# Query sums of squares laid out in rows, and their roots turned to tokens by one transposition

## Chip, cores and metric

The kernel runs on one core of a Trainium2 chip. The metric is the time of one execution on the device, in microseconds (us); lower is better. The engines are PE (TensorE), DVE (VectorE), ACT (ScalarE), POOL (GpSimd) and SP (which issues the weight loads). PSUM is used as four tiles of 128x1024 floats.

## The reference, cut to what matters

The reference is a gated block with four recurrent branches and an FFN, followed by two attention layers on 1024 tokens. The change touches the attention layers alone. There every query and key head is normalised over its own channels before the scores are taken:

```python
def rmsnorm_2(x, g):
    xf = x.astype(jnp.float32)
    y = xf * lax.rsqrt(jnp.mean(xf * xf, axis=-1, keepdims=True) + RMS_EPS)
    return (y * g.astype(jnp.float32)).astype(x.dtype)
...
    qb = rmsnorm_2(qb.reshape(B, S, H_B, D_HEAD), gq_b)
...
    qc = rmsnorm_2(q, gq_c)
...
    qd = rmsnorm_2(qd.reshape(B, S, H_D, 2, D_HEAD), gq_d)
...
        s = jnp.einsum('bqhgd,bkhd->bhgqk', qi, k).astype(jnp.float32) * scale
        p = jax.nn.softmax(s, axis=-1).astype(v.dtype)
```

Attention B has 8 query heads of 64 channels, C has 8 heads of 96, D has 4 pairs of heads of 64 whose two softmaxes are subtracted. (Attention A, a neighbourhood attention, comes first and keeps its own way of normalising.)

## The kernel before, in words

Activations lie with channels on the partitions and tokens along the free dimension. All work is written out by hand, engine by engine; the order on each engine is the order of the code, and semaphores do the rest. A PSUM job is opened with `opn` (L278): job n takes tile n % 4, and PE waits until job n-4 has been freed. So each job waits for the one four places earlier, whichever that is.

Each attention is a loop of 32 units (8 query tiles of 128 tokens for each pair of heads). `weave` (L247) takes one step of the loop, then one step of a side program that prepares the next pair: its projections, norms and rotations. `chain` (L258) spaces those side programs out.

One step of `attend_pairs` (B and C; PE L1098, ACT L2106, DVE L2955) is, on PE: S of unit s, two jobs (L1116 in B, L1125 in C); O of unit s-2, one job (L1136); T of unit s-1, two jobs that transpose the probabilities (L1147). DVE takes the maximum of each S tile (L2964), multiplies O by its gate, and scales the two tiles of probabilities of unit s (L2984, then L2223). ACT takes the exponentials of S (L2118), which frees the S tiles, and copies the T tiles out (L2128). In D (`att_d`, L1169) a step is T (L1182), S (L1196), and the product with the values into the tile of T (L1205); DVE copies that product out (L2936).

The side step for a query head or pair (`prep_b` L960, `prep_c` L1002, `prep_d` L1022 on PE) works like this. ACT copies the projection out of PSUM and squares it (L1766, L1768). Then `hq` (PE, L860) takes the sum of squares over the channels:

```python
                for t in range(NT):
                    mm = pe.matmul(pt[:, 2 * t:2 * t + 2], square[0:m, t * P:t * P + P],
                                   CST[0:m, CW[kind] + 6:CW[kind] + 8], start=True, stop=True)
```

Here a tile of 128 tokens of the squares is the stationary operand and two columns of constants move, so the sums come out with tokens on the partitions, 16 columns in all. `qroot` (ACT, L1782) makes a first guess of the root by a logarithm and an exponential of these 128x16 numbers; `hq` (DVE, L2683) improves it in three small steps and multiplies it by the scale of the scores into `RS`, from which the exponentials take their scale per token. The keys go another way: `sums` (PE, L411) holds 64 columns of constants and moves the squares, 128 tokens at a time, so the sums come out as one row per head and token tile; `seeds` (ACT, L1370) and `newton` (DVE, L2238) work on 128x128 numbers, and `spread` (PE, L427) spreads the root over the channels.

Behind the query sums PE runs another projection in the same side step: the gate of the pair in B (`gb`), the key in C (`kc`, with the gate `gc` ahead of it in the heads 4 and 6), the key in D (`kd`). The gate product is freed by ACT's Silu (`gate`, L1862), the key product of D by ACT's copy and square.

Of the kernel before, what the change touches and what calls it, by code (L numbers as in the profile page):

```python
# [60 lines left out]
def build(nc, a):  # L61
    with ExitStack() as ctx:
# [214 lines left out]
        def _(pe):  # L277
# [559 lines left out]

            cnt = {"hn": 0, "hq": 0, "rope": 0, "unit": 0, "prob": 0}

# [20 lines left out]
            def hq(name, kind, m=P, square=A(22)):  # L860

                pe.wait_ge(freed[bank(name)], turn(name))
                pt, n = opn(("hq", cnt["hq"]))
                cnt["hq"] += 1
                pe.wait_ge(freed[n % 4], n // 4)
                for t in range(NT):
                    mm = pe.matmul(pt[:, 2 * t:2 * t + 2], square[0:m, t * P:t * P + P],
                                   CST[0:m, CW[kind] + 6:CW[kind] + 8], start=True, stop=True)
                mm.then_inc(filled[n % 4], 1)

            def prep_a0():
# [48 lines left out]
            def prep_b0():  # L920
# [31 lines left out]
                rope(("qb", 0), cm("pB"), A(8))  # L952
                hq(("qb", 0), "w64")
                half = xhalves(("gb", 0), cols(wie, EG + 512))
                next(half)
                yield
                next(half)
                yield

            def prep_b(p):  # L960
                xgemm(("qb", p), cols(wie, EQB + p * P))
                yield
                rope(("qb", p), cm("pB"), A(8 + p % 2))
                hq(("qb", p), "w64")
                xgemm(("gb", p), cols(wie, EG + 512 + p * P))
                yield

# [34 lines left out]
            def prep_c(h):  # L1002
# [5 lines left out]
                yield  # L1008
                hq(("qc", h), "w96", 96)
                if h % 2 == 0 and p >= 2:  # L1010
                    xgemm(("gc", p), cols(wio, OG + p * P))
                gemm(("kc", h), cols(wckv, h * 128, 64, nk=1), rhs=lambda k: A(28), m=64, nk=1)
                yield
                pe.wait_ge(s_kraw, h - 1)
                hn(("kc", h), "w96", [A(22)], 96)
# [6 lines left out]
            def prep_d(h):  # L1022
                xgemm(("qd", h), cols(wio, OQD + h * P))
                yield
                hq(("qd", h), "w64")
                xgemm(("kd", h), cols(wio, OKD + h * P))
                yield
                hn(("kd", h), "w64", [A(22)])
# [322 lines left out]
        def _(act):  # L1351
# [403 lines left out]
            act.wait_ge(s_xlo[1], 3 * KD // 2)  # L1755
            cnt = {"hn": 0, "hq": 0, "unit": 0, "s": 0, "vs": 0}

# [24 lines left out]
            def qroot():  # L1782
# [85 lines left out]
            def prep_b0():  # L1868
# [26 lines left out]
                yield  # L1895
                qroot()
                yield
# [9 lines left out]
            def prep_b(p):  # L1907
                raw(("qb", p), A(8 + p % 2), A(22), gain=par("gqb"))
                yield
                qroot()  # L1910
# [64 lines left out]
            def prep_c(h):  # L1975
# [5 lines left out]
                yield  # L1981
                qroot()
                if h % 2 == 0 and p >= 2:
# [23 lines left out]
            def prep_d(h):  # L2007
# [5 lines left out]
                yield  # L2013
                qroot()
                raw(("kd", h), A(10 + h % 2), A(22), gain=par("gkd"), turned=(A(28), (0, 64), 8, s_rot_in[1]))
# [14 lines left out]
            def prep_d_halves(h):  # L2030
# [5 lines left out]
                yield  # L2036
                qroot()
                raw(("kd", h), A(10 + h % 2), A(22), gain=par("gkd"))
# [172 lines left out]
        def _(v):  # L2211
# [455 lines left out]

            cnt = {"hn": 0, "hq": 0, "unit": 0, "rope": 0}
            TT(SM[0:64, 30:31], PAR[0:64, PC["lq1"]:PC["lq1"] + 1], PAR[0:64, PC["lk1"]:PC["lk1"] + 1], ALU.mult).then_inc(s_dve_step, 1)
# [8 lines left out]
            def hb(x, g, m=P):  # L2678
                name = ("hb", cnt["hn"] - 1)
                STT(x[0:m, :], x[0:m, :], g[0:m], spread(name)[0:m, :], ALU.mult, ALU.mult).then_inc(freed[bank(name)], 1)  # L2680
                v.wait_ge(freed[bank(name)], turn(name))

# [74 lines left out]
            def prep_b0():  # L2757
# [8 lines left out]
                rope(A(8))  # L2766
                hq(RS[0], 0.125)
# [28 lines left out]
            def prep_c(h):  # L2796
                yield
                hq(RS[h % 4], 96 ** -0.5)
                rotate(A(CQ[h % 4]), A(27), 2, slice(64, 96))
                yield  # L2800
                hn()
                yield
# [3 lines left out]
            def prep_d(h):  # L2806
                yield
                if h == 0:
                    v.wait_ge(s_tab_in, 96)
                hq(RS[h % 2], 0.125)  # L2810
                rotate(A(8 + h % 2), A(27), 4)
                yield
                rotate(A(10 + h % 2), A(28), 4, i=1)
                hn()
# [228 lines left out]
            weave(att_b(), itertools.chain(chain(8, prep_b(1), prep_b(2)), prep_b(3), pause(1), lows(range(6)), pause(1),  # L3043
                                           together(lows([6]), half), itertools.islice(half, 6)))
# [196 lines left out]
```

## Time and profile before

| what | value |
|---|---|
| timed runs | 3949.8, 3935.42, 3944.11 us; median 3944.11 us |
| profiled execution, first to last instruction (its span) | 3944.5 us |
| PE busy | 3760.7 us, 95% of the span |
| DVE busy | 1829.2 us, 46% |
| ACT busy | 1296.4 us, 33% |
| POOL busy | 915.4 us, 23% |

The page gives the profiled execution's time as its span; the timed runs' median lies 0.4 us under it, so what lies around the span is too small to see here. A busy PE is not a PE at its peak: the matmuls' ends are modelled. In the views by time a row merges instructions of one line; its first number is the start, its second the length, and the bracket at its end tells how long the engine had waited and for whom.

### The profile page before, as it was taken

The numbers are of one execution on the slowest core, as the hardware profiler recorded it, in microseconds if no ns is written. First come the engines' busy times: TensorE is split into PE (matmuls) and PEld (weight loads), VectorE is DVE, ScalarE is ACT, GpSimd is POOL, SyncE is SP. The second block draws the span as 40 slices with busy tenths as digits, with TensorE's granted clock in tenths as the row PEclk, the third lists the DMA queues.
The fourth block names the chain that finished last, engine by engine and source line by source line (L and its number), as shares of the span: only waits on it lengthen the run. The fifth ranks groups of instructions, "written<-read, shape, count | busy, mean of one in ns | idle before, by whom it ended". The sixth has DMA issues, their size and how long they took to land.

```text
span 3944.5 us, 51836 instructions
## 1 busy us (share of the span) xinstructions
PE 3760.7 (95%) x21792; PEld 2962.8 (75%) x21792; DVE 1829.2 (46%) x2309; ACT 1296.4 (33%) x1523; POOL 915.4 (23%) x558
## 2 busy tenths in 40 slices
PE   8999999999999999999999899999999999988988
PEld 7778888878788778888888777766676566766667
DVE  6464455534733622101102556565743655465582
ACT  3243333332430111000001334455623665343351
POOL 4212222222233424333332411110022001111011
PEclk9999999999999999999999999999999999999999
DMA  4111111111125421111112211100121001111011
GB/s 144 33 46 52 46 51 44 49 54 46 49 86 191 129 86 48 48 49 48 48 48 101 82 55 43 38 22 9 52 76 42 13 12 26 30 25 25 17 54 67
DMA packets 276812, 215.32 MB, mean 55 GB/s; under 512 B 16272, under 2 KB 255024, under 8 KB 276592
## 3 DMA queue, kind: packets, MB, share of 16 engines
q1 hardware_dynamic: 257808, 150.31, 13.4%
q10 hardware_dynamic: 18784, 61.88, 4.5%
q8 instruction: 163, 2.67, 0.3%
q14 instruction: 57, 0.47, 0.0%
HBM read 170.27 MB, written 37.81 MB: 53 GB/s over the span
## 4 chain that ended last, share of the span: by engine, by line
PE 83%; DVE 10%; ACT 4%; issue 2%; ACTq 0%; DMA 0%; DVEq 0%; SPq 0%
PE ps L345 33%; PE ps L362 17%; PE ps L393 12%; DVE AR L2219 2%; PE ps L1125 2%; DVE SM L2964 2%; PE ps L624 2%; DVE AR L2227 2%; PE ps L327 1%; PE ps L1136 1%; PE ps L1116 1%; PE ps L1147 1%; PE ps L298 1%; PE ps L438 1%; PE ps L1196 1%
## 5 line engine op out<-in xcount | busy, mean ns | idle before, releaser
L3088 POOL CAST WH<-WR 128x1024 fp32r<-128x1024 f32 (+2 forms) x269 | 283.2, 1053 | 2892.1 <-DMA WR<-in_w_in 826.9
L3090 POOL TENSOR_TENSOR WL<-WR,WH 128x1024 fp32r<-128x1024 f32 (+2 forms) x269 | 593.5, 2206 | 21.5
L345 PE MATMUL ps<-XH,WH 128*128 128x512 f32 (+1 forms) x1968 | 498.5, 396 | 3.1 <-DVE AR L2219 1.7
L345 PE MATMUL ps<-XH,WL 128*128 128x512 f32 (+1 forms) x1968 | 488.3, 390 | 0.0
L345 PE MATMUL ps<-XL,WH 128*128 128x512 f32 (+1 forms) x1968 | 486.2, 389 | 0.0
L345 PEld LDWEIGHTS ps<-XH,WH 128*128 128x128 f32 (+1 forms) x1968 | 365.4, 188 | 87.3 <-issue 6.0
L345 PEld LDWEIGHTS ps<-XH,WL 128*128 128x128 f32 (+1 forms) x1968 | 368.9, 187 | 80.4
L345 PEld LDWEIGHTS ps<-XL,WH 128*128 128x128 f32 (+1 forms) x1968 | 367.1, 187 | 79.3
L2219 DVE TENSOR_TENSOR AR<-AR 128x512 f32<-128x512 f32 (+3 forms) x336 | 379.5, 1129 | 54.1 <-ACT AR L1625 38.0
L362 PE MATMUL ps<-ARR,WH 128*128 128x512 f32 x1600 | 396.1, 390 | 8.3 <-ACT ARR L1722 5.0
L362 PEld LDWEIGHTS ps<-ARR,WH 128*128 128x128 f32 x1600 | 300.4, 188 | 72.8 <-ACT ARR L1722 5.7
L2219 DVE TENSOR_TENSOR AR<-AR,ps 128x1024 f32<-128x1024 f32 (+2 forms) x72 | 84.7, 1176 | 544.5 <-PE ps L345 409.3
L2964 DVE TENSOR_REDUCE SM<-ps 128x1 f32<-128x1024 f32 x128 | 156.8, 1225 | 197.9 <-PE ps L1125 117.0
L2227 DVE SCALAR_TENSOR_TENSOR AR<-ps,AR 128x512 f32<-128x512 f32 (+2 forms) x122 | 59.3, 486 | 355.4 <-ACT AR L1376 245.7
L1740 ACT ACTIVATE AR<-ps 128x1024 f32<-128x1024 f32 x22 | 22.6, 1027 | 558.4 <-PE ps L345 558.3
L362 PE MATMUL ps<-ARR,WL 128*128 128x512 f32 x736 | 189.3, 392 | 0.0
L393 PE MATMUL ps<-XH,WH 128*128 128x512 f32 x672 | 185.3, 420 | 1.6 <-ACT AR L2058 1.6
L2118 ACT ACTIVATE AR<-ps,SM,AR 128x1024 f32<-128x1024 f32 x112 | 135.1, 1206 | 151.9 <-DVE SM L2227 145.6
L2223 DVE TENSOR_SCALAR AR<-AR,SM 128x1024 f32<-128x1024 f32 (+2 forms) x209 | 171.2, 819 | 7.5 <-DVE SM L2984 0.2
L393 PE MATMUL ps<-XH,WL 128*128 128x512 f32 x672 | 166.9, 390 | 0.0
L393 PE MATMUL ps<-XL,WH 128*128 128x512 f32 x672 | 166.0, 389 | 0.0
L362 PEld LDWEIGHTS ps<-ARR,WL 128*128 128x128 f32 x736 | 139.3, 189 | 29.0
(261 smaller groups left out, 5121.6 us busy)
## 6 DMA issues: line engine op xcount, KB each, us to landing
WR<-in_w_in SPq DMA_DIRECT2D x78, 512.0 KB, 3.8
WR<-in_w_ffn_in SPq DMA_DIRECT2D x44, 512.0 KB, 3.8
gates<-AR ACTq DMA_DIRECT2D x32, 512.0 KB, 2.9
AR<-gates SPq DMA_DIRECT2D x32, 512.0 KB, 3.9
H<-spill ACTq DMA_DIRECT2D x32, 512.0 KB, 5.7
WR<-in_w_in_e SPq DMA_DIRECT2D x26, 512.0 KB, 3.8
spill<-H ACTq DMA_DIRECT2D x24, 512.0 KB, 2.6
WR<-in_w_in_o SPq DMA_DIRECT2D x23, 512.0 KB, 3.9
```

The lines of the kernel that those rows point to most:

```text
L345: mm = pe.matmul(pt[0:m, h * 512:h * 512 + 512], wp[:, slot, k, 0:m], xp[:, k, h * 512:h * 512 + 512], start=i == 0, stop=i == 3 * KD - 1)
L362: mm = pe.matmul(pt[:, h * 512:h * 512 + 512], wp[:, w % 4, k, :], xp(k)[:, h * 512:h * 512 + 512], start=i == 0, stop=i == 3 * nk - 1)
L393: mm = pe.matmul(pt[:, h * 512:h * 512 + 512], wp[:, w % 4, k, :], xp[:, k, h * 512:h * 512 + 512], start=i == 0, stop=i == 3 * KD - 1)
L624: mm = pe.matmul(out, x1[r, c], later, start=True, stop=True)
L1125: mm = pe.matmul(pt[:, h * 512:h * 512 + 512], q(p, m)[0:96, rows], k(p, m)[0:96, h * 512:h * 512 + 512], start=True, stop=True)
L2118: act.activation(PROB[kind][i], PS[bank(("S", b, m))][:, :], ACT.Exp, scale=row_scale(kind, s, m), bias=SM[:, 20 + i:21 + i], accum_out=SM ...
L2219: return v.tensor_tensor(o, x, y, op)
L2223: return v.tensor_scalar(o, x, s1, None, op0)
L2227: return v.scalar_tensor_tensor(out=o, in0=x, scalar=s, in1=y, op0=op0, op1=op1)
L2964: v.tensor_reduce(SM[:, 34 + m:35 + m], PS[bank(("S", b, m))][:, :], AX.X, ALU.max)\
L3088: pool.tensor_copy(hi, full).then_inc(s_whi, 1)
L3090: pool.tensor_tensor(lo, full, hi, ALU.subtract).then_inc(s_wsplit, 1)
```

## The change

For 14 of the 16 query heads or pairs of B, C and D (all but the first two of C, which keep `hq`) the sums are taken as the keys' are, by `sums` with the constants stationary (job `qs`, L420). Their roots go through `seeds` and `newton` in 128x128. Then PE turns the rows of roots to tokens by one 128x128 transposition (job `qt`, new L881), and DVE reads the 16 columns that hold roots out of that PSUM tile and scales them into `RS` (`qscale`). The transposition stands behind the projection that follows the sums; DVE's `qscale` stands one side step later than `hq` did. A pause in DVE's side program of B is taken out, so that what follows keeps its step.

```diff
+            def qsums(name, kind, m=P, square=A(22)):
+                pe.wait_ge(freed[bank(name)], turn(name))
+                sums(("qs", cnt["qs"]), kind, [square], m)
+                cnt["qs"] += 1
+
+            def qturn():
+                spreads[0] += 1
+                pe.wait_ge(s_newton, spreads[0])
+                pt, n = opn(("qt", cnt["qs"] - 1))
+                pe.wait_ge(freed[n % 4], n // 4)
+                pe.transpose(pt[:, 0:P], A(23)[:, 2 * P:3 * P], IDENT).then_inc(filled[n % 4], 1)
...
             def prep_b(p):
...
                 rope(("qb", p), cm("pB"), A(8 + p % 2))
-                hq(("qb", p), "w64")
+                qsums(("qb", p), "w64")
                 xgemm(("gb", p), cols(wie, EG + 512 + p * P))
+                qturn()
                 yield
...
-                hq(("qc", h), "w96", 96)
+                qsums(("qc", h), "w96", 96)
                 if h % 2 == 0 and p >= 2:
                     xgemm(("gc", p), cols(wio, OG + p * P))
                 gemm(("kc", h), cols(wckv, h * 128, 64, nk=1), rhs=lambda k: A(28), m=64, nk=1)
                 yield
+                qturn()
                 pe.wait_ge(s_kraw, h - 1)
                 hn(("kc", h), "w96", [A(22)], 96)
...
             def prep_d(h):
...
-                hq(("qd", h), "w64")
+                qsums(("qd", h), "w64")
                 xgemm(("kd", h), cols(wio, OKD + h * P))
+                qturn()
                 yield
                 hn(("kd", h), "w64", [A(22)])
...
+            def qrows():
+                root(("qs", cnt["qs"]))
+                cnt["qs"] += 1
...
+            def qroots():
+                newton(("qs", cnt["qs"]), A(23))
+                cnt["qs"] += 1
+
+            def qscale(rs, scale):
+                name = ("qt", cnt["qs"] - 1)
+                v.wait_ge(filled[bank(name)], turn(name))
+                TS(rs.rearrange("p (g c) -> p g c", g=2), PS[bank(name)][:, 0:P].rearrange("p (g c) -> p g c", g=2)[:, :, 0:8],
+                   scale).then_inc(freed[bank(name)], 1)
                 v.wait_ge(freed[bank(name)], turn(name))
...
             def prep_b(p):
                 yield
                 rope(A(8 + p % 2))
-                hq(RS[p % 2], 0.125)
+                qroots()
+                yield
+                qscale(RS[p % 2], 0.125)
                 yield
```

In each place of ACT's side programs `qroot()` becomes `qrows()`; on DVE `prep_b0`, `prep_c` and `prep_d` are changed as `prep_b` is.

Three places show how the order moves. The first is PE in B, at the side step of the second pair: `ps` numbers are PSUM tiles, L847 is the rotation's product, L345 the gate's projection, L1116/L1132 is S, L1136/L1152 is O, L1147/L1163 is T. Before:

```order
L867 MATMUL ps2<-CST,AR 128x2 x8
L345 MATMUL ps3<-XH,WH 128x512 x8
...
L345 MATMUL ps3<-XL_50,WH 128x512 x8
L1116 MATMUL ps0<-AR 128x512
L1116 MATMUL ps1<-AR 128x512
...
L1136 MATMUL ps2<-AR 64x128 x16
L1147 MATMUL ps3<-CST,AR 128x128 x8
L1147 MATMUL ps0<-CST,AR 128x128 x8
```

And with the change:

```order
L420 MATMUL ps0<-AR,CST 64x128 x8
L345 MATMUL ps1<-XH,WH 128x512 x8
...
L345 MATMUL ps1<-XL_50,WH 128x512 x8
L881 MATMUL ps2<-CST,AR 128x128
L1132 MATMUL ps3<-AR 128x512
L1132 MATMUL ps0<-AR 128x512
...
L1152 MATMUL ps1<-AR 64x128 x16
L1163 MATMUL ps2<-CST,AR 128x128 x8
L1163 MATMUL ps3<-CST,AR 128x128 x8
```

The tile that O writes is now the gate product's (ps1), and the first T writes the tile of the transposed roots (ps2), where it wrote the gate product's tile before.

The second place is DVE at the same side step, with the change: L2247 of 128x128 is `newton`, L3001 the maxima of the next unit's S, L3021 with L2243 the scaling of its probabilities, and the last row is `qscale`.

```order
L2247 SCALAR_TENSOR_TENSOR AR<-ps0,AR 128x128
L2247 SCALAR_TENSOR_TENSOR AR<-AR 128x128 x2
L3001 TENSOR_REDUCE SM<-ps3 128x1
L2247 SCALAR_TENSOR_TENSOR SM<-SM,AR 128x1
L3001 TENSOR_REDUCE SM<-ps0 128x1
L2247 SCALAR_TENSOR_TENSOR SM<-SM,AR 128x1
L2239 TENSOR_TENSOR AR<-ps1,AR 128x128
L3021 RECIPROCAL SM<-SM 128x1
L2243 TENSOR_SCALAR AR<-AR,SM 128x1024
L3021 RECIPROCAL SM<-SM 128x1
L2243 TENSOR_SCALAR AR<-AR,SM 128x1024
L2243 TENSOR_SCALAR AR<-ps2 128x16
```

The row that frees the transposed roots' tile ps2 stands behind both scalings of the next unit; before, the four small instructions of `hq` stood together ahead of the maxima.

The third place is PE in D, with the change, from the end of the key's projection for pair 1: L1198 is T, L1212 S, L1221 the product with the values, L420 the key's sums.

```order
L345 MATMUL ps2<-XL_50,WH 128x512 x8
L881 MATMUL ps3<-CST,AR 128x128
L1198 MATMUL ps0<-CST,AR 128x128 x8
L1212 MATMUL ps1<-AR 128x512
L1212 MATMUL ps2<-AR 128x512
...
L1221 MATMUL ps0<-AR 128x128 x8
L420 MATMUL ps3<-AR,CST 64x128 x8
```

The second tile of S now is the key projection's (ps2), and the key's sums write the tile of the transposed roots (ps3); before, S wrote the tile of `hq` and the key's sums that of the key's projection.

## Rows read from the trace of the kernel before

**Rows 1.** Page part 4: chain that ended last, shares by engine.
```profile
PE 83%; DVE 10%; ACT 4%; issue 2%; ACTq 0%; DMA 0%; DVEq 0%; SPq 0%
```
**Rows 2.** Timeline of PE, second pair of B: start, length, line, shapes, count, [wait].
```profile
2683.11 1.84 PE L867 MATMUL ps<-CST,AR 128*128 128x2 f32 x16
2684.81 2.07 PE L345 MATMUL ps<-XH,WH 128*128 128x512 f32 x8
...
2699.69 1.09 PE L1147 MATMUL ps<-CST,AR 128*128 128x128 f32 x8
...
2702.36 1.99 PE L1116 MATMUL ps<-AR 64*128 64x512 f32 x8 [0.17 <-ACT AR L2118]
...
2708.79 1.99 PE L1116 MATMUL ps<-AR 64*128 64x512 f32 x8 [0.30 <-ACT AR L2118]
```
**Rows 3.** Timeline of PE in C: a key's sums in rows, and what follows.
```profile
3101.11 1.09 PE L420 MATMUL ps<-AR,CST 96*64 96x128 f32 x16 [0.39 <-ACT AR L2118]
3102.14 3.70 PE L1125 MATMUL ps<-AR 96*128 96x512 f32 x8
```
**Rows 4.** Timeline of ACT in C: first step of roots, query's and key's.
```profile
3091.47 0.27 ACT L1790 ACTIVATE AR<-ps,CST 128x16 f32<-128x16 f32 x1
...
3103.11 0.37 ACT L1374 ACTIVATE AR<-ps,CST 128x128 f32<-128x128 f32 x1
```
**Rows 5.** Timeline of DVE in C: later steps of roots, query's and key's.
```profile
3092.30 0.38 DVE L2227 SCALAR_TENSOR_TENSOR AR<-AR 128x16 f32<-128x16 f32 x2
3092.72 0.17 DVE L2223 TENSOR_SCALAR AR<-AR 128x16 f32<-128x16 f32 x1
...
3104.25 0.62 DVE L2227 SCALAR_TENSOR_TENSOR AR<-AR 128x128 f32<-128x128 f32 x2
```
**Rows 6.** Timeline of DVE, second pair of B: last scaling of probabilities.
```profile
2702.61 0.75 DVE L2223 TENSOR_SCALAR AR<-AR,SM 128x1024 f32<-128x1024 f32 x1
```
**Rows 7.** Timeline of DVE, first pair of B: both scalings of that step.
```profile
2623.57 2.42 DVE L2223 TENSOR_SCALAR AR<-AR,SM 128x1024 f32<-128x1024 f32 x1
...
2626.22 0.75 DVE L2223 TENSOR_SCALAR AR<-AR,SM 128x1024 f32<-128x1024 f32 x1
```
**Rows 8.** Timeline of PE, first pair of B: the next two S.
```profile
2624.53 1.99 PE L1116 MATMUL ps<-AR 64*128 64x512 f32 x8 [0.17 <-ACT AR L2118]
...
2631.34 1.99 PE L1116 MATMUL ps<-AR 64*128 64x512 f32 x8 [0.30 <-ACT AR L2118]
```
**Rows 9.** Timeline of PE in D: S and, a step later, T and S, pair 1.
```profile
3498.39 1.99 PE L1196 MATMUL ps<-AR 64*128 64x512 f32 x8
...
3516.18 1.94 PE L1182 MATMUL ps<-CST,AR 128*128 128x128 f32 x8 [3.93 <-DVE AR L2936]
3518.05 2.66 PE L1196 MATMUL ps<-AR 64*128 64x512 f32 x8
```
**Rows 10.** Windows in D: length, busy PE, PEld, DVE, ACT, POOL; PEclk; DMA; GB/s.
```profile
3516.20:3518.00 1.80, 1.80 (x8) 1.52 (x8) 1.73 (x3) 0.92 (x2) 0.00 (x0) 0.50 0.00 0
```
**Rows 11.** Timeline of PE in D: T and S, pair 3.
```profile
3725.36 1.94 PE L1182 MATMUL ps<-CST,AR 128*128 128x128 f32 x8 [3.93 <-DVE AR L2936]
3727.23 3.79 PE L1196 MATMUL ps<-AR 64*128 64x512 f32 x8
```
**Rows 12.** Timeline of PE, end of A: two O jobs, then B's first S.
```profile
2582.67 2.08 PE L1085 MATMUL ps<-AR 128*64 128x64 f32 x64
2585.42 1.99 PE L1116 MATMUL ps<-AR 64*128 64x512 f32 x8 [0.66 <-ACT AR L1864]
```
**Rows 13.** Timeline of PE in C while D's first pair is prepared.
```profile
3392.87 1.09 PE L1147 MATMUL ps<-CST,AR 128*128 128x128 f32 x8
...
3396.42 3.70 PE L1125 MATMUL ps<-AR 96*128 96x512 f32 x8
...
3404.42 1.06 PE L1147 MATMUL ps<-CST,AR 128*128 128x128 f32 x8 [1.38 <-ACT AR L2118]
```
**Rows 14.** Timeline of DVE at the same step: last scaling of probabilities.
```profile
3395.90 0.75 DVE L2223 TENSOR_SCALAR AR<-AR,SM 128x1024 f32<-128x1024 f32 x1
```

More of the change, by code:

```diff
@@ L836, in _ @@
             J["ffn_out"] = J[("ffn_out", 2, 0)]
-            cnt = {"hn": 0, "hq": 0, "rope": 0, "unit": 0, "prob": 0}
+            cnt = {"hn": 0, "hq": 0, "qs": 0, "rope": 0, "unit": 0, "prob": 0}
             def rope(name, mat, x, m=P):
@@ L952, in prep_b0 @@
                 rope(("qb", 0), cm("pB"), A(8))
-                hq(("qb", 0), "w64")
+                qsums(("qb", 0), "w64")
                 half = xhalves(("gb", 0), cols(wie, EG + 512))
@@ L1024, in prep_d @@
                 yield
-                hq(("qd", h), "w64")
+                qsums(("qd", h), "w64")
                 xgemm(("kd", h), cols(wio, OKD + h * P))
+                qturn()
                 yield
@@ L1755, in _ @@
             act.wait_ge(s_xlo[1], 3 * KD // 2)
-            cnt = {"hn": 0, "hq": 0, "unit": 0, "s": 0, "vs": 0}
+            cnt = {"hn": 0, "hq": 0, "qs": 0, "unit": 0, "s": 0, "vs": 0}
             def rotated(dst, src, starts, half, landed=s_rot_in[0]):
@@ L1895, in prep_b0 @@
                 yield
-                qroot()
+                qrows()
                 yield
@@ L1909, in prep_b @@
                 yield
-                qroot()
+                qrows()
                 last = ("O", BASE["B"] + 8 * (p - 2) + 7)
@@ L1981, in prep_c @@
                 yield
-                qroot()
+                qrows()
                 if h % 2 == 0 and p >= 2:
@@ L2013, in prep_d @@
                 yield
-                qroot()
+                qrows()
                 raw(("kd", h), A(10 + h % 2), A(22), gain=par("gkd"), turned=(A(28), (0, 64), 8, s_rot_in[1]))
@@ L2036, in prep_d_halves @@
                 yield
-                qroot()
+                qrows()
                 raw(("kd", h), A(10 + h % 2), A(22), gain=par("gkd"))
@@ L2665, in _ @@
             norm(3, "ne")
-            cnt = {"hn": 0, "hq": 0, "unit": 0, "rope": 0}
+            cnt = {"hn": 0, "hq": 0, "qs": 0, "unit": 0, "rope": 0}
             TT(SM[0:64, 30:31], PAR[0:64, PC["lq1"]:PC["lq1"] + 1], PAR[0:64, PC["lk1"]:PC["lk1"] + 1], ALU.mult).then_inc(s_dve_step, 1)
@@ L2680, in hb @@
                 STT(x[0:m, :], x[0:m, :], g[0:m], spread(name)[0:m, :], ALU.mult, ALU.mult).then_inc(freed[bank(name)], 1)
+                v.wait_ge(freed[bank(name)], turn(name))
+            def qroots():
[6 more added lines that the diff above has]
+                   scale).then_inc(freed[bank(name)], 1)
                 v.wait_ge(freed[bank(name)], turn(name))
@@ L2766, in prep_b0 @@
                 rope(A(8))
-                hq(RS[0], 0.125)
+                qroots()
+                yield
+                qscale(RS[0], 0.125)
                 yield
@@ L2772, in prep_b @@
                 rope(A(8 + p % 2))
-                hq(RS[p % 2], 0.125)
+                qroots()
+                yield
+                qscale(RS[p % 2], 0.125)
                 yield
@@ L2797, in prep_c @@
                 yield
-                hq(RS[h % 4], 96 ** -0.5)
+                qroots()
                 rotate(A(CQ[h % 4]), A(27), 2, slice(64, 96))
                 yield
+                qscale(RS[h % 4], 96 ** -0.5)
                 hn()
@@ L2809, in prep_d @@
                     v.wait_ge(s_tab_in, 96)
-                hq(RS[h % 2], 0.125)
+                qroots()
                 rotate(A(8 + h % 2), A(27), 4)
                 yield
+                qscale(RS[h % 2], 0.125)
                 rotate(A(10 + h % 2), A(28), 4, i=1)
@@ L3042, in _ @@
             half = half_in("wout_e_half", 48)
-            weave(att_b(), itertools.chain(chain(8, prep_b(1), prep_b(2)), prep_b(3), pause(1), lows(range(6)), pause(1),
+            weave(att_b(), itertools.chain(chain(8, prep_b(1), prep_b(2)), prep_b(3), lows(range(6)), pause(1),
                                            together(lows([6]), half), itertools.islice(half, 6)))
```

## The prediction

> **What bounds the kernel now.** I read the chain of waits first: PE holds 83% of it, DVE 10%, ACT 4% [rows 1]. The reader is to see that work taken from PE is worth its length only where PE itself is the last to be ready. So I went on to the timelines by engine at each place of the change, to see who is waited for there.
>
> In B the loop is set by a chain of latencies, not by the sum of PE's work: S, the maximum on DVE, the exponential on ACT, and the next S, which waits for ACT (brackets of 0.17 and 0.30). One turn takes 2708.79 - 2702.36 = 6.43 us [rows 2]. A late S therefore makes the whole loop late. In C both kinds of step occur: at one key's sums PE waits 0.39 us for ACT [rows 3], and works through elsewhere. D's T waits for DVE; its rows come below, where their numbers are used.
>
> **The change part by part.** All sums are set against the profiled execution, 3944.5 us, which stands 0.4 us over the median of the runs.
>
> *PE's own work.* The old query sums take 2684.81 - 2683.11 = 1.70 us to the next projection [rows 2]. Sums in rows take 3102.14 - 3101.11 = 1.03 us [rows 3]. That is -0.67 for each head. A transposition is added. No row of the trace shows a single one: eight in a batch take 1.09 us [rows 2], so 0.14 us each. The bounds are 0 (wholly under the matmuls beside it) and 0.27 (twice its share); I take 0.14, as it stands among streaming matmuls like those of the batch. Net -0.53 a head, -7.4 us for 14 heads if PE were last everywhere.
>
> The Trainium skill, "TensorE: Matmul & The Clock Gate", section "Part 4: PE-mode transpose", gives some 275 ns for a 128x128 transposition inside a kernel; by that figure, as an estimate, the 14 transpositions would cost 14 x (0.275 - 0.14) = 1.9 us more and the forecast would be 3963.9. The batches of eight at 0.14 us each speak against it for transpositions in a row, and no run so far shows one alone.
>
> *Roots on ACT and DVE.* ACT's steps grow from 0.27 to 0.37 us, two of them: +0.2 [rows 4]. Two of DVE's steps grow from 0.38 to 0.62: +0.24; `qscale` is another small step, 0.17 by the nearest row, 0.29 as a bound if it goes like ACT's read of PSUM [rows 4, 5]. I take 0.2. In B these lie beside the gate's projection, which starts right behind the sums and has 24 matmuls of 512 columns; if that cover were gone, they would cost 0.5 us a head.
>
> *Which job waits for which: B.* This is the largest term. PSUM tiles rotate by four, and two jobs became three (sums, gate, transposition). Counted through, the first T of the pair's step now lands on the tile of the transposed roots. DVE frees that tile in `qscale`, which stands behind both scalings of the next unit's probabilities. Before, T needed the gate product's tile, long free, and followed O without a wait. The path is now: S, maxima, exponentials, last scaling, `qscale`, T, T, next S. Queued behind the waiting T on PE are the other T and the next S, and everything in the loop waits for that S.
>
> Second pair: the last scaling ends at 2702.61 + 0.75 = 2703.36 [rows 6]; PE's shorter side step brings it 0.6 earlier, `qscale` adds 0.2: T at 2702.96, where it stood at 2699.69. Two T follow at about 1.0 us each, so S comes at 2704.95, not at 2702.36 [rows 2]: +2.6 us. The third pair has the same pattern: +2.6. First pair: the last scaling ends at 2626.22 + 0.75 = 2626.97, after a pair of slower scalings [rows 7], T is at 2626.57 by the same working, S at 2628.57 instead of 2624.53 [rows 8]: +4.0. There the next turn was 2631.34 - 2624.53 = 6.81 us [rows 8] and falls to the 6.43 of an ordinary one: +3.6 stays. Together **+8.8**.
>
> PE's saving of 0.53 is in these already (the 0.6).
>
> *The clock.* In front of that T, PE now stands still from the end of O (about 2699.1 in the second pair) to 2702.96: some 3.8 us. In the trace of before, waits of 3.93 us are followed by a granted clock of 0.50, which is 1.2 of 2.4 GHz [rows 9 to 11]: T takes 1.94 us instead of 1.09, S 2.66 or 3.79 instead of 1.99. That costs 0.85 + 0.67 = 1.5 us, or 0.85 + 1.8 = 2.65. I take the middle, 2.1, for each of the three pairs: **+6.3**, ends 0 (the clock holds, which no row excludes in B) and 8.
>
> *From A to B.* The first pair's side steps lie in A. O now needs the tile of the gate product, and S stands behind it. Before, S waited 0.66 us for that gate, with an O of 2.08 us (two jobs, 1.04 each) ahead [rows 12]. Now one O follows the gate: +1.04 - 0.66 = **+0.4**.
>
> *C, six heads.* Heads 4 and 6 have the gate's projection between sums and transposition; PE is last there: -0.53 each. In the other four ACT and DVE are last [rows 3, 13], and their added steps count: between +0.05 and +0.45, I take +0.2. Sum -1.1 + 0.8 = **-0.3**, ends -3.2 (all as heads 4 and 6) and +2.7 (all at 0.45).
>
> *D's first pair, inside C's loop.* The same collision as in B: T, at 3392.87 before, waits for `qscale` behind the last scaling, which ends at 3395.90 + 0.75 = 3396.65 [rows 13, 14]. T is at 3396.65 - 0.6 + 0.2 = 3396.25, two T and a key's sums follow (3 x 1.03), so S is at 3399.3, not at 3396.42: +2.9. The next step held waits of 1.38 and 0.39 on PE [rows 3, 13], which take up to 1.8 of it: +1.1. The clock's fall again costs 2.1, of which I let half be hidden: +1.1. Together **+2.2**, ends 0 and 5.
>
> *D, pairs 1 to 3.* S's second tile is now the key projection's, and the key's sums need the tile that `qscale` frees. But DVE sets the following T with a wait of 3.93 us [rows 9, 11]: PE may be late by that much without cost, and gains nothing by being early. I take **0**; the ends are 3 x -0.53 = -1.6 and one more clock fall each, 3 x 1.5 = +4.5 [rows 9].
>
> Sum: 8.8 + 6.3 + 0.4 - 0.3 + 2.2 + 0 = +17.4, so 3944.5 + 17.4, rounded: **3962 us**.
>
> **The rivals.**
>
> *The late S is taken back (other side).* Each turn in B holds waits on PE of about 0.5 us (0.17 and 0.30 are two of them [rows 2]). If they are slack, the seven turns between two side steps give back 7 x 0.5 = 3.5 us, more than the 2.6 lost. Then PE's savings come through: 14 x -0.53 = -7.4, 3937 us, faster than before. It decides if turns behind a late S are shorter than 6.43 us. Against it: those waits are for ACT, which itself waits for S. For it: the first pair's 6.81 shows that turns differ. Chance 0.12.
>
> *The waits come, the clock stays.* The B term is 8.8 and the clock's 6.3 in B and 1.1 in D's first pair are gone: 17.4 - 7.4 = +10.0, 3954.5 us. For it: no wait of this length stands in B's trace, so its clock there is untried. Against it: rows 9 to 11. Chance 0.25.
>
> *D's pairs pay as well.* The added wait of S or of the key's sums passes through DVE's chain: each pair costs one clock fall, 3 x 1.5 = +4.5, 3966.5 us. For it: S stands ahead of DVE's maxima there. Against it: 3.93 us of wait on the way. Chance 0.08.
>
> **How the numbers follow.** The forecast has 0.55. A measurement of this kernel can tell about 0.3%, 11.8 us, from no change, so "the same" reaches from 3932 to 3956. Faster needs the first rival and some luck besides: 0.05 of its 0.12. The same: the other 0.07 of it, 0.18 of the second rival and 0.05 of the forecast, 0.30. Slower: 0.50 + 0.07 + 0.08 = 0.65. The range: the forecast's bounds are 3962 - 8 = 3954 and 3962 + 8 (the clock +1.7, C +3, D +3.3) = 3970; the second rival with C's lower end and a smaller loss in the first pair lowers it to 3946, the third with the clock at its upper end raises it to 3973. Outside are most of the first rival and a few chances above.
>
> **What would show it.** In the changed kernel's trace: sums at about 1.03 us; in B, a T with a wait of 3 to 4 us right after an O in three steps, released by DVE's 128x16 scaling; PE's clock at 0.50 behind it; the turns elsewhere still 6.43 us; S-to-S turns of about 9 to 11 us at the three steps. It is wrong if that T starts without a wait, if the turns after it are shorter, if T still takes 1.09 us behind the wait, or if D's pairs grow or shrink by more than 1 us each.

## The result, and the profile after

The changed kernel takes 3954.49 us (median of 8 runs), the kernel before 3943.57 us (8 runs beside them): a ratio of 1.0031, 95% interval 1.0019 to 1.0042, or 12 us (7 to 17). Slower, since the interval leaves out no change, but by little: the ratio is just past the 0.3% that the prediction said a measurement can tell, and the median lies inside the band of 3932 to 3956 that it counted as the same. The forecast was 3962 us, the range 3946 to 3973.

The profiled execution lasts 3950.0 us, 5.5 more than the one before. To see where these come from, the starts of the same S in both timelines of PE are subtracted. S starts once a turn and every side step pushes it, so the differences split the span without gaps.

| stretch | forecast, us | profile after minus before, us |
|---|---|---|
| start to the first norm ahead of attention A (no instruction there is changed) | 0 | -7.25 |
| from there to B's first S | +0.4 | +0.4 |
| B (32 turns) | +8.8 and +6.3 | +14.5 |
| C, up to D's first query | -0.3 | -0.1 |
| D's first pair, inside C's loop | +2.2 | +0.5 |
| D to its last S | 0 | -2.5 |
| sum | +17.4 | +5.5 |

The first row is scatter of the start: the first norm's squares on ACT, in the timeline of before and then of after.

```profile
1387.41 1.06 ACT L1382 ACTIVATE AR<-H 128x1024 f32<-128x1024 f32 x1 [13.65 <-DVE H L2219]
```

```profile
1380.16 1.06 ACT L1398 ACTIVATE AR<-H 128x1024 f32<-128x1024 f32 x1 [12.69 <-DVE H L2239]
```

In the other runs below it stands between 1378.7 and 1393.7. The second row scatters as well, from -0.9 to +3.0 in those runs. Behind the start this profile is 12.8 us longer than before, near the 12 of the timed runs. So the stretches are what can be compared, and the whole time of one profile is not.

The page of after: busy time by engine, then the chain's shares.

```profile
PE 3753.4 (95%) x21806; PEld 2954.5 (75%) x21806; DVE 1829.7 (46%) x2309; ACT 1298.9 (33%) x1523; POOL 914.5 (23%) x558
...
PE 83%; DVE 9%; ACT 5%; issue 2%; ACTq 0%; DMA 0%; DVEq 0%; SPq 0%
```

PE is busy 7.3 us less and the time is longer all the same: a saving on the busiest engine that went into waits. The chain's shares [rows 1] hardly move and don't show it.

The second pair of B, where [rows 2] stood before: PE's timeline of after, the transposition and what follows.

```profile
2682.85 1.09 PE L420 MATMUL ps<-AR,CST 128*64 128x128 f32 x16
2683.87 2.14 PE L345 MATMUL ps<-XH,WH 128*128 128x512 f32 x8
...
2694.93 0.27 PE L881 MATMUL ps<-CST,AR 128*128 128x128 f32 x1
2695.13 1.99 PE L1132 MATMUL ps<-AR 64*128 64x512 f32 x8
2697.66 1.97 PE L1152 MATMUL ps<-AR 128*64 128x128 f32 x32 [0.54 <-ACT AR L1884]
2702.96 3.60 PE L1163 MATMUL ps<-CST,AR 128*128 128x128 f32 x16 [3.33 <-DVE AR L2243]
2706.48 1.99 PE L1132 MATMUL ps<-AR 64*128 64x512 f32 x8
```

And DVE at that moment, where [rows 6] stood: the last scaling of probabilities, and behind it `qscale`.

```profile
2701.84 0.76 DVE L2243 TENSOR_SCALAR AR<-AR,SM 128x1024 f32<-128x1024 f32 x1
2702.64 0.17 DVE L2243 TENSOR_SCALAR AR<-ps 128x16 f32<-128x16 f32 x1
```

`qscale` ends at 2702.81, T starts at 2702.96 after 3.33 us of idle, and the two T together take 3.60 us instead of 2.07. The window over them: length, busy PE, PEld, DVE, ACT, POOL, PEclk.

```profile
2702.96:2706.48 3.52, 3.52 (x16) 3.19 (x16) 0.00 (x0) 1.02 (x1) 0.00 (x0) 0.52 0.00 0
```

The granted clock is 0.52 of 2.4 GHz, as behind D's waits before [rows 9, 10].

### The profile page after: what moved, and what is told of

It reads as the page before. It is cut to its first block, busy times and chain, and to the rows that moved or that the text cites. A ratio compares the mean times of both kernels' runs of the same rounds, so it can differ in the third digit from the quotient of the medians.

```text
span 3950.0 us, 51891 instructions
## 1 busy us (share of the span) xinstructions
PE 3753.4 (95%) x21806; PEld 2954.5 (75%) x21806; DVE 1829.7 (46%) x2309; ACT 1298.9 (33%) x1523; POOL 914.5 (23%) x558
## 4 chain that ended last, share of the span: by engine, by line
PE 83%; DVE 9%; ACT 5%; issue 2%; ACTq 0%; DMA 0%; DVEq 0%; SPq 0%
PE ps L345 33%; PE ps L362 17%; PE ps L393 12%; PE ps L1141 2%; DVE AR L2239 2%; DVE SM L3001 2%; PE ps L624 2%; DVE AR L2247 2%; PE ps L1163 1%; PE ps L327 1%; PE ps L1132 1%; PE ps L1152 1%; PE ps L420 1%; PE ps L438 1%; DVE SM L2962 1%
## 5 line engine op out<-in xcount | busy, mean ns | idle before, releaser
L345 PE MATMUL ps<-XH,WH 128*128 128x512 f32 (+1 forms) x1968 | 496.9, 395 | 3.9 <-DVE AR L2239 1.7
L345 PE MATMUL ps<-XH,WL 128*128 128x512 f32 (+1 forms) x1968 | 486.9, 389 | 0.0
L345 PE MATMUL ps<-XL,WH 128*128 128x512 f32 (+1 forms) x1968 | 486.3, 389 | 0.0
L345 PEld LDWEIGHTS ps<-XH,WH 128*128 128x128 f32 (+1 forms) x1968 | 364.4, 187 | 89.5 <-issue 7.2
L345 PEld LDWEIGHTS ps<-XH,WL 128*128 128x128 f32 (+1 forms) x1968 | 367.6, 187 | 79.8
L345 PEld LDWEIGHTS ps<-XL,WH 128*128 128x128 f32 (+1 forms) x1968 | 367.1, 187 | 79.2
L3001 DVE TENSOR_REDUCE SM<-ps 128x1 f32<-128x1024 f32 x128 | 156.7, 1224 | 210.4 <-PE ps L1141 115.0
L2247 DVE SCALAR_TENSOR_TENSOR AR<-ps,AR 128x512 f32<-128x512 f32 (+2 forms) x122 | 60.9, 499 | 352.8 <-ACT AR L1392 257.8
L2243 DVE TENSOR_SCALAR AR<-AR,SM 128x1024 f32<-128x1024 f32 (+2 forms) x209 | 171.6, 821 | 7.3
```

The source lines that it names most:

```text
L345: mm = pe.matmul(pt[0:m, h * 512:h * 512 + 512], wp[:, slot, k, 0:m], xp[:, k, h * 512:h * 512 + 512], start=i == 0, stop=i == 3 * KD - 1)
L2243: return v.tensor_scalar(o, x, s1, None, op0)
L2247: return v.scalar_tensor_tensor(out=o, in0=x, scalar=s, in1=y, op0=op0, op1=op1)
L3001: v.tensor_reduce(SM[:, 34 + m:35 + m], PS[bank(("S", b, m))][:, :], AX.X, ALU.max)\
```

## Experiments

All stretches are in us, each profile against the first one of before. "Early" and "late" tell where DVE's `qscale` stands: ahead of the next unit's maxima, or behind its scalings. Of e3, e4, e5, e8, e10 and e11 there is one execution each; their profiles are read and not their times.

| kernel | B | C | D's first pair | rest of D |
|---|---|---|---|---|
| the change (late everywhere in B and D) | +14.5 | -0.1 | +0.5 | -2.5 |
| e1: B early | -1.2 | +4.9 | +1.5 | -2.5 |
| e2: B and D early | -1.5 | +7.5 | -1.7 | +0.3 |
| e3: change, late wait over-filled | +36.8 | -0.4 | +1.3 | -2.3 |
| e5: same, over-filled less | +18.3 | +1.7 | +1.3 | -2.2 |
| e8: same, filled to fit | +8.9 | +4.3 | +1.6 | -2.0 |
| e4: e1, transposition ahead of the projection | +19.6 | +5.3 | +0.3 | -2.1 |
| e6: B, D's first pair early, C as before | -1.4 | +1.1 | -2.6 | -2.0 |
| e9: e6 again | -1.4 | +3.1 | -2.6 | -0.6 |
| e7: e6 with C changed | -1.2 | +4.1 | -1.7 | -2.8 |
| e10: e1 with D as before | -1.6 | +5.0 | +1.9 | +0.9 |
| e11: before again | -0.4 | -1.5 | +1.7 | 0.0 |

### Is it the late release of the tile? (e1, e2)

```diff
             def prep_b(p):
                 yield
                 rope(A(8 + p % 2))
                 qroots()
-                yield
                 qscale(RS[p % 2], 0.125)
                 yield
+                yield
```

> In B, for pairs 1 to 3, DVE scales the transposed roots straight behind their three steps of improvement, ahead of the next unit's maxima, not behind its scalings. No instruction is added or taken away; one of 0.17 us is moved. The theory of the prediction (T waits because its tile is freed late): the wait of 3.3 to 4.9 us ahead of T in three steps of B goes, T takes 1.07 us at full clock, and the turns from S to S there, 13.0, 11.35 and 11.2 us with the change, fall to 6.5 +- 0.3 as before the change. The stretch of B, +14.5 us with the change, becomes -1 to -2 (PE's saving), and the whole time falls by some 15.5 us: 3939 (3934 to 3945). Rival, the added work itself (the single transposition, the roots in 128x128 on DVE and ACT) holds the loop up: the three turns stay above 10 us and the time at 3954.

Measured: the stretch of B is -1.2, the three turns are 6.47, 6.42 and 6.55 us. PE's timeline of e1, second pair of B:

```profile
2692.81 0.27 PE L881 MATMUL ps<-CST,AR 128*128 128x128 f32 x1
2693.01 1.99 PE L1132 MATMUL ps<-AR 64*128 64x512 f32 x8
2695.53 1.97 PE L1152 MATMUL ps<-AR 128*64 128x128 f32 x32 [0.54 <-ACT AR L1884]
2697.43 1.97 PE L1163 MATMUL ps<-CST,AR 128*128 128x128 f32 x16
2699.43 1.99 PE L1132 MATMUL ps<-AR 64*128 64x512 f32 x8
```

All the work that the change adds is still there and costs B nothing; 0.17 us of DVE in another place made 15.7 us. (The -1.2 may in part be scatter: before's own second profile, e11, stands at -0.4.) The rival is out. The whole time missed the expectation, though: 3946.52 us (12 runs) against 3939.45 for before (23 runs), 1.0017 (1.0004 to 1.0029), not 0.999, and above the 3934 to 3945 expected. This interval and that of the change overlap, so it is the stretches that show the gain, not the times. The rest of the change is dearer than the one profile of after had shown; C, below, is where.

For e2 the same line is moved in D, ahead of `prep_d`'s second pause.

> As the run before, and the same move in D: the transposed roots are scaled ahead of the next step. Theory: D's first pair, prepared inside C's loop, loses its wait of 3.97 us ahead of T, its turn from S to S falls from 13.97 to 9.0 +- 0.5 us, but the turns on either side gave most of that back (the stretch is only +0.5 us with the change), so -0.5 to -2 is left. In pairs 1 to 3 the wait of 4.2 us ahead of the key's sums goes, but DVE sets the maxima behind it: each pair gains 0.2 to 1 us. Together 1 to 5 us under the run before, 3936 (3930 to 3943). Rival, D's wait lies on the path as B's does: each of the three pairs gains 4 us, and the time is 12 us or more under the run before.

Measured: 3947.21 us, 1.0013 (1.0002 to 1.0024), no different from e1 and above the 3930 to 3943 expected. D's first pair came out at -1.7, 3.2 under e1; its turn at the late place falls from 13.97 to 10.1, not quite to 9. For the other pairs both theories were wrong: they lost 2.8 us by it. In the timeline of e2 the wait ahead of the key's sums (L420) is gone; it now stands ahead of the second T below, with the slow T and S that before had [rows 9].

```profile
3503.71 1.09 PE L420 MATMUL ps<-AR,CST 128*64 128x128 f32 x16
3506.00 1.06 PE L1198 MATMUL ps<-CST,AR 128*128 128x128 f32 x8 [1.19 <-DVE AR L2973]
3507.09 1.99 PE L1212 MATMUL ps<-AR 64*128 64x512 f32 x8
3509.00 2.05 PE L1221 MATMUL ps<-AR 128*128 128x128 f32 x16
3511.65 1.10 PE L438 MATMUL ps<-AR,CST 64*64 64x128 f32 x32 [0.60 <-DVE AR L2247]
3516.69 1.94 PE L1198 MATMUL ps<-CST,AR 128*128 128x128 f32 x8 [3.93 <-DVE AR L2973]
3518.56 2.59 PE L1212 MATMUL ps<-AR 64*128 64x512 f32 x8
```

With the change, the same place in the timeline of after:

```profile
3503.00 0.27 PE L881 MATMUL ps<-CST,AR 128*128 128x128 f32 x1
3503.11 1.03 PE L1198 MATMUL ps<-CST,AR 128*128 128x128 f32 x8
3505.57 1.99 PE L1212 MATMUL ps<-AR 64*128 64x512 f32 x8 [1.43 <-ACT AR L1784]
3507.49 2.05 PE L1221 MATMUL ps<-AR 128*128 128x128 f32 x16
3513.71 1.98 PE L420 MATMUL ps<-AR,CST 128*64 128x128 f32 x16 [4.17 <-DVE AR L2243]
3515.61 1.97 PE L1198 MATMUL ps<-CST,AR 128*128 128x128 f32 x8
3517.51 2.61 PE L1212 MATMUL ps<-AR 64*128 64x512 f32 x8
...
3523.57 1.07 PE L1198 MATMUL ps<-CST,AR 128*128 128x128 f32 x8 [0.43 <-DVE AR L2973]
```

There the wait is 4.17 us, but while PE stands, DVE gets on with its chain, and the next T waits 0.43 us (last row), not 3.93. This repeats: in all nine profiles with the late release the turns in which the slow T and S stood before, one in each pair, take 15.7, 17.0 and 17.0 us; in e2 and the three profiles with D's old sums they take 16.3 to 17.7, 17.8 to 18.6 and 18.4 to 18.8. A late release that costs B 15 us is worth some 2 us in D.

### Is the clock's fall a cost of its own? (e3, e5, e8)

The wait is kept and PE kept busy in it, with matmuls whose results nobody uses, in the unread half of the tile that T waits for:

```diff
+                    if kind == "B" and s in (2, 10, 18):
+                        for c in range(5 if s == 2 else 3):
+                            pe.matmul(PS[J[("qt", s // 8 + 1)] % 4][:, 512:1024], q(p, 0)[0:64, 0:P], k(p, 0)[0:64, 0:512],
+                                      start=True, stop=True)
                     if 1 <= s < nu + 1:
```

> The change as it is, with PE kept busy in front of the late T of B: 19, 13 and 13 more matmuls of 64x512, whose results are not used, go into the unread half of the tile of the transposed roots between O and T. The wait for the tile stays (T starts at the same time); only the idle engine ahead of it is gone. Theory, the clock's fall is a cost of its own: the granted clock behind stays near 1, the pair of T takes 2.1 us, not 3.5 to 3.65, and the turns from S to S, 13.0, 11.35 and 11.2 us, fall by 1.9, 1.5 and 1.5 to 11.1, 9.85 and 9.75. Rival, another engine sets the next S anyway: the turns stay within 0.3 us of what they are with the change.

> The filled run again with fewer matmuls, since there each took 0.436 us, not the 0.25 that it was sized by, and the filling ran 6 us past the end of the wait: 10, 7 and 7 (4.4, 3.05 and 3.05 us) in waits of 4.9, 3.3 and 3.3 us. Theory, the clock's fall is a cost of its own: T starts when it starts with the change, the pair of T takes 2.0 us, not 3.5 to 3.65, and the turns from S to S, 13.0, 11.35 and 11.2 us, fall to 11.1, 9.85 and 9.75. Rival, another engine sets the next S anyway: the turns stay within 0.3 us of the change's.

> The filling of the late T's wait in B for the third time, with 5, 3 and 3 matmuls: each took 0.885 us in the run before (two records of 0.44), so 4.4, 2.65 and 2.65 us in waits of 4.9, 3.3 and 3.3. Theory, the clock's fall is a cost of its own: T starts within 0.3 us of where it starts with the change (9.42, 7.83 and 7.77 us behind its S), the pair of T takes 2.0 us, not 3.5 to 3.65, and the turns from S to S, 13.0, 11.35 and 11.2 us, fall to 11.1 to 11.4, 9.75 to 9.85 and 9.7 to 9.8; the stretch of B goes from +14.5 to +9.6. Rival, another engine sets the next S anyway: the turns stay within 0.3 us of the change's.

The first two were sized wrongly, from S's rows in B (eight records in 1.99 us, 0.25 each). There S alternates between partitions 0 to 63 and 64 to 127; the filling uses the first 64 alone, and its records take 0.44 us each, 0.885 a matmul. C's S, which does not alternate in this way, takes 3.60 to 3.70 for eight records. That two halves work side by side in B fits these rows; no run tests it by itself. The filling ran past the wait, T came late (+36.8 and +18.3 in B), though it took 1.97 us. The third fits. Its timeline, second pair of B (L1157 is the filling, L1167 T):

```profile
2705.64 1.99 PE L1132 MATMUL ps<-AR 64*128 64x512 f32 x8
2708.17 1.97 PE L1152 MATMUL ps<-AR 128*64 128x128 f32 x32 [0.54 <-ACT AR L1888]
2710.07 2.84 PE L1157 MATMUL ps<-AR 64*128 64x512 f32 x6
2713.43 1.94 PE L1167 MATMUL ps<-CST,AR 128*128 128x128 f32 x16 [0.52 <-DVE AR L2247]
2715.29 1.99 PE L1132 MATMUL ps<-AR 64*128 64x512 f32 x8
```

and the window over that T, PEclk third from the end:

```profile
2713.43:2715.29 1.86, 1.86 (x16) 1.69 (x16) 0.00 (x0) 0.68 (x1) 0.00 (x0) 1.00 0.00 0
```

T starts 7.79 us behind its S, as with the change (7.83), and takes 1.94 instead of 3.60 at the full clock. The three turns are 11.17, 9.65 and 9.65, shorter by 1.83, 1.70 and 1.57. B goes from +14.5 to +8.9: the wait alone costs 8.9 us, the clock 5.6. The rival is out. (Its one time, 3964.96 us, has the start up to attention A 12.7 us later than after's own profile, and says nothing on this.)

### What hides the roots? (e4)

```diff
-                xgemm(("gb", p), cols(wie, EG + 512 + p * P))
                 qturn()
+                xgemm(("gb", p), cols(wie, EG + 512 + p * P))
```

> As the first run, and in B's pairs 1 to 3 the transposition stands ahead of the gate's projection, not behind it. PE then waits in the open for the roots: ACT's two steps, DVE's rotation of the query and three steps. Theory (the projection is what hides the roots): a wait of 2.7 us (1.6 to 4) ahead of each of the three transpositions, and S of each of those steps later by as much than in the first run; 8 us in all (5 to 12). Rival, the roots are ready in any case, or the wait is taken back before S: no wait above 0.5 us, and B within 1 us of the first run.

The gate's projection hides more than was thought: the waits are 5.84, 3.86 and 3.86 us, and B is 20.8 us longer than in e1, not 8. In the timeline of e4 (third pair) the clock pays again: the two rows behind take 3.76 and 3.01 us where after has 2.14 and 1.99.

```profile
2781.28 1.09 PE L420 MATMUL ps<-AR,CST 128*64 128x128 f32 x16
2786.23 0.48 PE L881 MATMUL ps<-CST,AR 128*128 128x128 f32 x1 [3.86 <-DVE AR L2247]
2786.36 3.76 PE L345 MATMUL ps<-XH,WH 128*128 128x512 f32 x8
2789.92 3.01 PE L345 MATMUL ps<-XH,WL 128*128 128x512 f32 x8
```

In the first pair DVE is still at the unit's scalings, one of 2.73 us, when the sums are done. In the other two it stands idle for 1.15 us, until the rotation's product is there, and then the three steps of the rotation (3.7 us) and the roots' three (0.94) fill the wait. The estimate was too small for these, and it had no fall of the clock in it.

### C's price, and the parts put together (e6, e7, e9)

e7 has `qscale` early in B and in D's first pair and late in D's others; e6 and e9 are the same with C's six heads back at `hq`.

```diff
                 rotate(A(8 + h % 2), A(27), 4)
+                if h == 0:
+                    qscale(RS[0], 0.125)
                 yield
-                qscale(RS[h % 2], 0.125)
+                if h:
+                    qscale(RS[h % 2], 0.125)
```

> The scaling ahead of the next step in B and in D's first pair, behind it in D's pairs 1 to 3, as with the change; C's six heads as before the change. Theory: the parts add up. Against before, B's stretch -1.2 us, C's own code 0 but for the scatter of the clock, D's first pair -1.7, D's pairs 1 to 3 -2.5 (the wait stands ahead of the key's sums, where DVE's chain hides the clock's fall): -5.4 us, 0.9986 of before (0.9974 to 0.9998). Rival, the gain of D's pairs was scatter of that one profile: their stretch within 1 us of before, and the time at 0.9993.

> As the run before it, with C's heads changed too: the pair of runs gives the price of C's six heads. Theory: DVE and ACT are last in C, so the six heads bring +1 us by themselves, and at the third head the longer wait ahead of the second T (2.43 us) lets the clock fall in most profiles, for 3 us more: 1 to 5 us over the run before it, 0.9996 of before (0.9985 to 1.0007). Rival, PE's saving comes through in C: 6 x -0.53 = -3 us against the run before it.

> The kernel with the scaling early in B and in D's first pair, late in D's other pairs, and C's heads as before, once more, for a second interval: the stretches of its profile add up to -4.9 us, 0.9988 of before. Theory: 0.9980 to 0.9999 here too, B's stretch -1.4 +- 0.3, D's first pair -2.6 +- 0.5, D's other pairs -2.0 to -2.5; the S of C that took 3.70 us in one profile and 6.51 in another may be either. Rival, the stretches do not repeat: B or D off by over 1 us, and no gain in the time.

Measured: e6 3936.72 us, 0.9995 (0.9983 to 1.0007); e9 3940.18 us, 0.9993 (0.9981 to 1.0006); e7 3943.87 us, 1.0010 (1.0001 to 1.0019), above the 0.9985 to 1.0007 expected. B repeats within 0.3 us and D's first pair within 1. The rest of D gained 2.0 in e6 and 0.6 in e9, where one more S ran at the lower clock (3.12 us): there e9 missed. No version is shown to beat the kernel before; that of e6 and e9 stands 2 to 3 us under it, within the intervals. With C changed the time is 0.15% higher (intervals that overlap), and in none of the nine profiles does C come out shorter by PE's saving of 3 us (-0.4 is the lowest), so e7's rival is out.

Why C costs: mostly its third head. Before, the second T there waited 1.39 us and S took 3.70 [rows 3]:

```profile
3099.65 1.06 PE L1147 MATMUL ps<-CST,MSK 128*128 128x128 f32 x8 [1.39 <-ACT AR L2118]
```

With the change that T waits 2.43 us, and S falls to the lower clock. Counted from the T ahead of the sums, PE is there 0.40 earlier by its shorter sums, DVE's maxima start 0.34 later behind the wider roots, and ACT's exponential comes another 0.3 later. (The last is so in e6 and e9 too, where C is as before and the wait is 1.72; what causes it was not traced.) So PE's saving itself becomes part of the wait. The timeline of after:

```profile
3103.92 1.06 PE L1163 MATMUL ps<-CST,MSK 128*128 128x128 f32 x8 [2.43 <-ACT AR L2138]
3105.25 0.30 PE L881 MATMUL ps<-CST,AR 128*128 128x128 f32 x1 [0.27 <-ACT AR L2138]
3105.48 1.71 PE L420 MATMUL ps<-AR,CST 96*64 96x128 f32 x16
3107.12 6.42 PE L1141 MATMUL ps<-AR 96*128 96x512 f32 x8
```

This S is slow (5.7 to 6.5 us) in 8 of the 9 profiles with C changed and in 1 of the 4 with C as before. So the fall is likelier, not certain: in e3 the same wait left S at 3.70, in e6 a wait of 1.72 did not. Other S of C fall in some profiles of either kind. C's first S took 6.90 us before, 5.5 to 7.0 in ten of the 13 profiles, and 3.67 in that of after. It stands ahead of C's first changed head, so this is scatter, 3.2 us in after's favour, which the -0.1 of its C hides. The 24th S of C (5.40 before) is slow in seven of the nine and in two of the four.

### Why D came out better (e10, e11)

The trace of before shows, behind the old sums of D's first pair, projections at the lower clock:

```profile
3373.08 1.92 PE L867 MATMUL ps<-CST,AR 128*128 128x2 f32 x16 [0.27 <-ACT MSK L2118]
3374.86 2.68 PE L345 MATMUL ps<-XH,WH 128*128 128x512 f32 x8
3377.34 3.02 PE L345 MATMUL ps<-XH,WL 128*128 128x512 f32 x8
```

and the trace of after, behind the new ones, none:

```profile
3380.35 1.09 PE L420 MATMUL ps<-AR,CST 128*64 128x128 f32 x16 [0.26 <-ACT MSK L2138]
3381.38 2.12 PE L345 MATMUL ps<-XH,WH 128*128 128x512 f32 x8
3383.34 1.99 PE L345 MATMUL ps<-XH,WL 128*128 128x512 f32 x8
```

e10 puts `hq` back in D's four pairs (PE, ACT and DVE), with B early and C changed; e11 is the kernel before, with no edit.

> The scaling early in B, C with the change, D's four pairs as before the change. In the trace of before, the projections behind two of the fourteen old sums (D's first and second pair, both behind a wait for ACT) run at the lower clock: the first two rows of eight matmuls take 2.68 and 3.02, and 3.31 and 2.39 us, not 2.1 and 1.98; behind the new sums they run at full clock. Theory: the narrow matmuls of the old sums, 128x2, hold the clock down there, and D's gain comes from their removal. So here the falls are back: 1 to 2 us each behind the sums of D's first and second pair, D's first pair back to 0 +- 0.7 of before, the turn of S in which the second pair's sums stand (17.8 us before, 17.0 with the change) at 17.8 +- 0.4. Rival, those falls were scatter of one profile: the two projections at full clock, these stretches 1.5 us shorter than before.

> The kernel before, with no edit, for a second profile: what of the differences is scatter. Theory (old sums and clock): the projections behind the sums of D's first and second pair are slow again, by 1 to 2 us each, and nowhere behind the other twelve. B's stretch within 0.3 us of the first profile, C's within 6 (S of single turns at 3.7 or 5.4 to 7 us as the clock falls out), the start up to attention A within 10. Rival: full clock behind both.

e11 has both falls again (3.76 and 3.18, 3.17 and 2.55), and none behind the other twelve. e10 has the first (2.92 and 2.81) and not the second (2.09 and 1.99; the turn is 16.2 us, not 17.8), so half of its expectation failed; its D's first pair stands at +1.9, not 0, as one more S of C ran slowly there, 4.6 us. First pair: three of three with the old sums, and the turn from S to S takes 22.95 to 24.77 us; none of ten with the new, 20.70 to 20.75. Second pair: two of three with the old sums, none of ten with the new.

The trace holds a clearer place. C's first two heads keep `hq` in every kernel here, and their old sums follow projections without any wait. In the timeline of before:

```profile
3052.41 4.24 PE L867 MATMUL ps<-CST,AR 96*128 96x2 f32 x32
3056.59 8.27 PE L298 MATMUL ps<-AR,WR 128*64 128x512 f32 x12
```

Four such records of L298 take 1.93 us at full clock, so twelve take 5.8. Behind these 32 narrow records they take 6.9 to 8.5 us in all 13 profiles; the granted clock is 0.50 from 3056.6 to 3060.0 here. So here the clock falls without any wait ahead of the sums. Since both kernels have it, it is no part of the difference; the new sums were not tried there.

## Why the prediction was right, and where not

**B's tiles: right.** Forecast +8.8, measured 8.9 in e8, where the clock stays. T of the second pair was put at 0.2 us behind the end of the last scaling and stood at 0.36 (2702.96 - 2702.60). (That its start is the very 2702.96 of the forecast is luck: this profile's start is 7.25 us early, and the first pair had lost 6.4.) e1 shows that it is the place of `qscale` and nothing else. The turns behind stay what they were to 0.4 us (the first pair's 6.81 is 6.79, and did not fall to 6.43), so the rival by which the late S is taken back is out.

**The clock in B: right, with other rows.** Forecast +6.3, measured 5.6 (14.5 - 8.9). The forecast took one slow T and a slow S; the runs have two slow T (3.60 us instead of 2.07) and an S at 1.99, so that the sum is as near as it is by some luck. The turns of 9 to 11 us named as a sign were too low beside its own sum: they are 13.0, 11.35 and 11.2. The rival by which it stays, 3954.5 us, is nearly the median that was measured, and is out all the same: in the trace every late T of B runs at about half clock. The median is lower than the forecast for other reasons.

**A to B: +0.4 and +0.4**, but the other profiles scatter there from -0.9 to +3.0, so the agreement of this one is in part luck.

**The transposition: 0.14 us taken.** The next matmul starts 0.20 us behind its start in B and 0.11 in D; its record is 0.27 long. So in PE's order it costs 0.11 to 0.20, since the next matmul starts inside it. The Trainium skill, "TensorE: Matmul & The Clock Gate", section "Part 4: PE-mode transpose", has some 275 ns inside a kernel, for bf16: the length of the f32 record here agrees with that.

**C: the step "+0.2 each" failed**, for the third head above all. It counted what ACT and DVE add, and neither that PE's saving would lengthen the wait nor what the longer wait does to the clock: +1 us on T and about +2.7 on S when it falls. Heads 4 and 6, put at -0.53, gave -0.3 each in the profile of e7, and heads 3 and 5 +0.4 and +0.1. By stretch, C changed stands at 3.6 us (mean of nine), C as before at 0.7 (mean of four), each scattering by 2 to 3: a price near 3 us, give or take as much, at the forecast's upper end of +2.7. The -0.1 in the profile of after, so near the forecast's -0.3, is luck.

**D's first pair: mis-sized**, +2.2 forecast, +0.3 to +1.6 measured in six profiles. The collision was as told, in the timeline of after:

```profile
3401.99 1.22 PE L1163 MATMUL ps<-CST,AR 128*128 128x128 f32 x8 [3.97 <-DVE AR L2243]
```

Its turn became longer by 5.0 us and the next shorter by 2.0, together +3.0, where the forecast without PE's saving has 2.2 + 0.6 = 2.8. But the step "PE's own work" priced the old sums by their own length, 1.70 us, and left out what they did to the clock behind them: the turn of that side step became shorter by 2.45 us, not by 0.53. (Before's second profile, e11, stands at +1.7 itself, since its falls there were longer.)

**D's other pairs: the step "I take 0" failed** by some 2 us (0.6 to 2.8 in nine profiles). That DVE covers the wait was right. That the wait ahead of the key's sums would take the place of T's 3.93 us, and leave its slow T and S off DVE's path, was not foreseen. The second pair shrank by 2.0 us, more than the 1 that the prediction named as a sign of being wrong. The rival by which these pairs pay is out on the whole: an added wait of S is there (1.43 us), and the turns behind give it back.

The forecast of 3962 was 7.5 us high, and its +17.4 lies just over the timed interval of 7 to 17. Of the 7.5, 0.9 is the base, one execution's span of 3944.5 in place of the median of 3943.57; the two are not quite one quantity, since a run's time stands 1.8 us above its span (3951.81 and 3950.0). The rest is within what the terms of D gained and C scatters by. Between the change and e1 the ratio falls by 0.14%, 5.5 us, while B's stretch falls by 15.7. In these two profiles C and D's first pair differ by 6 us the other way, and the intervals of the two ratios are 4 to 5 us to either side; so the times do not contradict the stretches, and do not show more.

## What to carry to other kernels

When tiles rotate by count, one job more on the path moves every later job onto another neighbour: write out which job each one now waits for, and where on its engine that neighbour's release stands. A release of 0.17 us belongs ahead of the long work that comes next on its engine, unless the engine that waits would otherwise stand still at a worse place. And price a wait on PE like those of B here (3.3 to 4.9 us) twice: once for its length, once for the matmuls behind it at half clock.

## What the runs showed of the hardware

- **The clock can fall behind busy matmuls.** At the 32 records of 96x2 of C's first two heads, which no wait precedes, it fell in all 13 profiles (twelve projection records behind them took 6.9 to 8.5 us instead of 5.8). Behind D's sixteen records of 128x2, with a wait of 0.26 to 0.42 us ahead, it fell in five of six places (2.68 and 3.02 us for projections of 2.1 and 1.98), and behind the new sums at those two places in none of twenty. Behind the other old sums of B, C and D no fall was seen. What in the old sums does it, their form or their greater length, no run here separates.
- **One place can run at either clock.** C's first S, behind the same wait of 1.54 or 1.55 us, took 5.60 us in e6 and 6.98 in e9, and the third head's S 6.51 and 3.70: the same kernel twice. Behind the waits of 3.28, 3.33 and 4.92 us in B the clock fell at every late T that was not filled. The Trainium skill, "TensorE: Matmul & The Clock Gate", section "Part 1: The HAM clock gate (the "warmup" mystery)", says of the slow matmuls at a kernel's start that their number differs from run to run of the same kernel; the two profiles show the like in the middle of one.
- **Filling a wait keeps the clock.** Six records of useless work ahead of T gave back 1.7 us of T's length, with a last wait of 0.52 us left.
